# Layer norms behind two output projections: one half-split group in place of two

## The chip, the cores and the metric

The kernel is one program on one NeuronCore of a Trainium2 chip. The metric is device time in microseconds (us) of one launch. It does one inference step of a 2-layer encoder with 1024 features for 544 tokens: 512 prompt tokens and 32 sample tokens, held side by side as columns.

## The reference, cut to what matters

Each layer has four residual blocks, each followed by a layer norm over the 1024 features of a token. The two norms that matter here are the second and the third.

```python
x = layer_norm(ALPHA * x + 0.5 * swiglu(x, w_ffn1_in, w_ffn1_out), g[0], b[0])
mix = ...                       # three gated branches
x = layer_norm(ALPHA * x + mix @ w_out, g[1], b[1])
o = softmax((x @ mem_w_q) K^T / 16) V        # four heads, 256 memory tokens
x = layer_norm(ALPHA * x + o @ mem_w_o, g[2], b[2])
x = layer_norm(ALPHA * x + 0.5 * swiglu(x, w_ffn2_in, w_ffn2_out), g[3], b[3])

def layer_norm(x, g, b):
    mu = mean(x); var = mean((x - mu) ** 2)
    return (x - mu) * rsqrt(var + EPS) * g + b
```

`x @ w_out` is called `wo` in the kernel, `o @ mem_w_o` is `co`, and the outputs of the two feed-forward blocks are `f1o` and `f2o`.

## The kernel before, in words

**Layout.** Features lie on the 128 partitions in 8 chunks (`KC`), tokens on the free axis (`T` = 544, two halves of `TH` = 272). The residual stream is `Y`. A matrix product is made of three: each operand is split into a high and a low part (`XH`, `XL`; `WH`, `WL`), and PE adds high x high, high x low and low x high in PSUM. One output group is 8 input chunks x 2 halves x 3 products = 48 matmuls of 128x272; one half of a group is 24.

**Weights.** All weights stream through five slots `WR`/`WH`/`WL` in one fixed order of chunks of 512 KB (`PHASES`). SP reloads a slot when PE has released it (`w_used`), ACT copies it to `WH` (`convert`, called through `hi_to`, which converts all chunks up to a number), POOL subtracts to get `WL` (L327). So the chunk that is five further on can only be loaded and converted once a group is finished.

**Order.** Nothing is scheduled by a planner: each engine's list is written out by hand, and the engines meet at semaphores that are waited for by constant counts (`USES`, `SPLITS`, `SUMS` hold them).

**Norm behind a projection.** `proj_rest` on PE issues the groups of `wo` or `co`. After each whole group DVE adds it to `Y` and adds `Y` and its square to the running sums `YS`, `QS` (`residual`), with the square from ACT (`square`). The groups in `SPLIT` are treated by halves of the tokens: PE does their first halves, then `norm_sums` (a product of `YS` and `QS` with a matrix of ones, in full f32, two passes for each product), then `second_half`. That one starts with two of the eight input chunks of the second half, calls `norm_last(.., 0)` (ones x the split groups' own `Y` and squares, which completes the sums of the first half of the tokens), and goes on with the rest of the second halves. In the trace these are `PS<-LNT,CST` and `PS<-Y,CST`. DVE (`layer_norm`, `head`) reads the mean (L1388), squares it, forms the variance (L1350), ACT forms the reciprocal root (`rstd`), and then for each of 8 chunks DVE subtracts and scales, ACT writes `XH` and `Y`, DVE writes `XL` (`lo`).

**What follows.** The next product (`quad`, for `cq` behind `wo` and for `f2i` behind `co`) starts with four output groups at once and takes the input chunk by chunk as `XL` arrives: per chunk 9 matmuls on groups 0 to 2; after the eight chunks of the first half 24 matmuls of group 3; then the same for the second half. 192 matmuls in all. After the fourth chunk it calls `norm_last(.., 1)` for the second half of the tokens. In the same stretch ACT converts two weight chunks: one after its fourth chunk of the first half (`if c == 3 and not last: hi_to(c0 + 3)`) and one in the second half.

`f1o` and `f2o` are built in the same way by `ffn_out`, with one split group (group 7, 22 input chunks); behind `f1o` comes the quad of `win`. The change does not touch them.

Before the change `SPLIT` gives two split groups (6 and 7) to `wo` and `co`:

```python
SPLIT = [(7,), (6, 7), (6, 7), (7,)]
def second_half(l, i, parts):
    for g, (j, tiles) in enumerate(parts):
        if g == 0:
            part(l, j, of(1, tiles[:2]))
            norm_last(l, i, 0)
            tiles = tiles[2:]
        part(l, j, of(1, tiles), w_used[j % SLOTS])
```

Of the kernel before, what the change touches and what calls it, by code (L numbers as in the profile page):

```python
# [28 lines left out]
KC = D // 128  # L29
# [24 lines left out]
for _n, _c in PHASES:  # L54
# [10 lines left out]
FIRST = 3  # L65


USES = [{"f1i": 21, "f1o": 4, "win": 5, "memk": 4, "memv": 2, "wo": 3, "cq": 1, "co": 3, "f2i": 21, "f2o": 4},
        {"f1i": 21, "f1o": 3, "win": 4, "memk": 4, "memv": 2, "wo": 3, "cq": 1, "co": 2, "f2i": 21, "f2o": 3},
        {"f1i": 1, "win": 1, "cg": 4, "cq": 1, "f2i": 1}, {"f1i": 1, "win": 1, "cg": 4, "cq": 5, "co": 1, "f2i": 1}]  # L70
UBASE = [{n: sum(u[m] for m in list(u)[:list(u).index(n)]) for n in u} for u in USES]
UL = [sum(u.values()) for u in USES]


SPLIT = [(7,), (6, 7), (6, 7), (7,)]
SPLITS = [sum(len(g) for g in SPLIT[:i]) for i in range(5)]

SUMS = [sum(KC - len(g) for g in SPLIT[:i]) for i in range(5)]
# [30 lines left out]
def build(nc, io):  # L109
    with ExitStack() as ctx:  # L110
# [149 lines left out]
        def chunk_done(l, j):  # L260

            s, n = chunk_at(l, j)
            return w_used[s], n + 2
# [68 lines left out]
        def _(pe):  # L332
# [135 lines left out]
            n_of = {"f1o": 0, "wo": 1, "co": 2, "f2o": 3}  # L468
# [19 lines left out]
                        second_half(l, n_of[name], parts[1:])  # L488

            def proj_rest(l, name, n, H, Lo, start):  # L490
                for m in range(start, KC - 2):
                    b, use = pair(name, m)
                    pe.wait_ge(*freed(l, b, name, use))
                    gemm(l, CBASE[name] + m, chunk_tiles(2 * b, H, Lo))
                parts = [(CBASE[name] + m, chunk_tiles(2 * pair(name, m)[0], H, Lo)) for m in SPLIT[n_of[name]]]
                for m, (j, tiles) in zip(SPLIT[n_of[name]], parts):
                    b, use = pair(name, m)
                    pe.wait_ge(*freed(l, b, name, use))
                    part(l, j, of(0, tiles), S["half_mm"])
                norm_sums(n)  # L500
                second_half(l, n_of[name], parts)
# [7 lines left out]
            for l in range(L):  # L509
# [8 lines left out]
                win = CBASE["win"]  # L518
# [11 lines left out]
                for h in (0, 1):  # L530
                    m = mm(PS[:, 4 + h, 0:TH], SMALL[0:16, SM_WA:SM_WA + 128], GA[0:16, hs(h)], True, True)
# [3 lines left out]
                for h in (0, 1):  # L535
                    m = mm(PS[:, 6 + h, 0:TH], SEL[64:128, :], GA[64:128, hs(h)], True, True)
# [16 lines left out]
                for c in (0, 1):  # L553
                    for h in (0, 1):
                        m = mm(PS[:, 4 + 2 * c + h, 0:TH], SMALL[:, SM_PW + c * 128:SM_PW + (c + 1) * 128], UP[:, ch(c, h)],
                               True, True)
# [151 lines left out]
                for j in range(8):  # L708
                    n = l * KC + j
# [62 lines left out]
                for g in (0, 1):  # L772
                    for i in range(5):
                        n = 128 if i < 4 else NS
# [5 lines left out]
                        for e in (0, 1):  # L780
                            h = 2 * g + e
                            a = A[:, h * NP_ + i * 128:h * NP_ + (i + 1) * 128] if i < 4 else AS[0:NS, h * NS:(h + 1) * NS]
                            m = mm(PS[64 * e:64 * e + 64, bank, o:o + n], VT[0:n, i * 256 + h * 64:i * 256 + (h + 1) * 64],
                                   a, i == 0, True)
# [30 lines left out]
                for i in range(4):  # L815
                    u = i % 2
                    pe.wait_ge(*freed(l, u, "memv", i // 2))
                    for s in (0, 1):
                        w_, n = chunk_at(l, CBASE["memv"] + 2 * i + s)
# [118 lines left out]
        def _(act):  # L938
# [36 lines left out]
            for l in range(L):  # L975
# [89 lines left out]
                def proj_out(l, name, n):  # L1065
                    c0 = CBASE[name]
                    hi_to(c0 + 4)
                    for m in range(KC - 2):
                        square(n, m)
                        hi_to(c0 + m + 5)  # L1070

# [12 lines left out]
                win = CBASE["win"]  # L1084
# [260 lines left out]
        def _(ve):  # L1345
# [22 lines left out]
            def layer_norm(l, i, scale, j0, j1):  # L1368


                n = 4 * l + i
                last = n == 4 * L - 1
                first = l * SPLITS[4] + SPLITS[i]

                def residual_last(h):
                    for g, m in enumerate(SPLIT[i]):
                        if h == 0:
                            ve.wait_ge(S["half_mm"], first + g + 1)
                        else:
                            ve.wait_ge(*chunk_done(l, j0 + m if len(SPLIT[i]) == 2 else j0 + 21))  # L1380
                        settle(ve)
                        y = Yf[:, ch(m, h)]
                        stt(y, PS[:, 2 * pair(NAME[i], m)[0] + h, 0:TH], scale, y, ALU.mult, ALU.add).then_inc(S["y_last"], 1)

                def head(h):
                    ve.wait_ge(S["st_s"], 2 * n + h + 1)
                    settle(ve)
                    ve.tensor_scalar(MEAN[:, hs(h)], PS[:, 4 + 2 * h, 0:TH], 1.0 / D, None, ALU.mult)  # L1388
                    ve.drain()  # L1389
                    tt(YS[:, hs(h)], MEAN[:, hs(h)], MEAN[:, hs(h)], ALU.mult)  # L1390
                    ve.wait_ge(S["st_q"], 2 * n + h + 1)
                    settle(ve)
                    ve.drain()
                    stt(RSTD[:, hs(h)], PS[:, 5 + 2 * h, 0:TH], 1.0 / D, YS[:, hs(h)], ALU.mult,
                        ALU.subtract).then_inc(S["st_rd"], 1)
                    ve.drain()
                    ve.tensor_scalar(RSTD[:, hs(h)], RSTD[:, hs(h)], 0.0, EPS / ALPHA ** 2, ALU.max, ALU.add).then_inc(S["var"], 1)

                def sub(h, c):
                    y = Yf[:, ch(c, h)]  # L1400
                    tt(y, y, MEAN[:, hs(h)], ALU.subtract)

                def mul(h, c):
                    y = Yf[:, ch(c, h)]
                    tt(y, y, RSTD[:, hs(h)], ALU.mult).then_inc(S["ln_d"], 1)

                def lo(h, c):
                    ve.wait_ge(S["y_fin"], 16 * n + 8 * h + c + 1)
                    settle(ve)
                    tt(XL[:, ch(c, h)], Yf[:, ch(c, h)], XH[:, ch(c, h)].bitcast(F32), ALU.subtract).then_inc(S["x_ready"], 1)  # L1410

                ve.drain().then_inc(S["stats_ready"], 1)
                residual_last(0)
                head(0)
                for h in (0, 1):
                    for c in range(2):
                        sub(h, c)
                    ve.wait_ge(S["rstd"], 2 * n + h + 1)
                    settle(ve)
                    for c in range(KC):  # L1420
                        if c + 2 < KC:
                            sub(h, c + 2)
                        ve.drain()  # L1423
                        mul(h, c)
                        if c and not last:
                            lo(h, c - 1)
                        if h == 0 and c == 2:
                            residual_last(1)
                        if h == 0 and c == 5:
                            head(1)  # L1430
                    if not last:
                        lo(h, KC - 1)
# [20 lines left out]
            for l in range(L):  # L1453
# [31 lines left out]

                def proj_out(l, name, i, j1):
                    clear_sums()
                    for m in range(KC - 2):
                        ve.wait_ge(*chunk_done(l, CBASE[name] + m))
                        settle(ve)  # L1490
                        residual(l, i, m, 1.0 / ALPHA)
                    layer_norm(l, i, 1.0 / ALPHA, CBASE[name], j1)
# [612 lines left out]
```

## Time and profile before

| | |
|---|---|
| median of 3 runs | 2979.3 us (2976.28 to 2981.07) |
| the profiled execution | 2980.57 us |
| its span in the trace | 2978.8 us |
| TensorE busy | 2901.0 us, 97% |
| VectorE, ScalarE, GpSimd busy | 1046.8, 911.6, 1079.6 us |
| mean granted clock of TensorE | 0.997 |
| weights loaded | 450 chunks of 512 KB |

The span runs from the first to the last instruction in the trace, and 1.8 us of the execution lie outside it. A row of a timeline gives the start, the time taken, the engine and line, output<-inputs and the count; a bracket gives idle time of that engine just before and what ended it. The rows of PE overlap, so the time that one matmul costs is the distance between starts. L337 is the helper that issues every matmul, L940 that of every ScalarE function, L1347 and L1350 those of VectorE's two- and three-operand operations.

### The profile page before, as it was taken

The page shows a single profiled execution, that of the slowest core. Times are in us where ns is not written, and L with a number is a line of the kernel's source. Part 1 is how long each engine was busy: PE and PEld are TensorE (multiplying, and loading weights), DVE is VectorE, ACT ScalarE, POOL GpSimd, SP SyncE. Part 2 cuts the span into 40 slices and gives each one's busy share as a digit, 9 for nine tenths or more (in the row PEclk, how much of TensorE's full clock was granted, in tenths as well). Part 3 has the DMA queues.
Part 4 walks back from the last instruction along what each step waited for, and adds up shares of the span by engine and source line. Part 5 has one row for each costly group of instructions (what it writes and reads, how often), then busy time and mean ns, then how long its engine had stood idle before and what let it go on. Part 6 is the DMA issues. An engine that isn't in the chain of part 4 may idle for free.

```text
span 2978.8 us, 53268 instructions
## 1 busy us (share of the span) xinstructions
PE 2901.0 (97%) x22374; PEld 2778.6 (93%) x22374; DVE 1046.8 (35%) x1851; ACT 911.6 (31%) x1398; POOL 1079.6 (36%) x451
## 2 busy tenths in 40 slices
PE   8999999999999999999999999999999999999997
PEld 8999998699998899999999999986999988999997
DVE  3111245643435561111241112465435264511113
ACT  3222243422334252222242222434223342422222
POOL 3433423034362234433334334331343622344331
PEclk9999999999999999999999999999999999999999
DMA  4222223022252122222222222220222511222221
GB/s 151 85 90 86 86 65 104 22 80 86 93 198 71 43 75 89 84 88 89 86 82 85 89 87 86 81 80 29 80 88 95 194 64 50 79 85 85 91 86 66
DMA packets 75702, 257.04 MB, mean 86 GB/s; under 512 B 10704, under 2 KB 15696, under 8 KB 74256
## 3 DMA queue, kind: packets, MB, share of 16 engines
q1 hardware_dynamic: 67376, 239.55, 24.9%
q10 hardware_dynamic: 8160, 15.05, 1.4%
q8 instruction: 131, 2.15, 0.3%
q14 instruction: 35, 0.29, 0.0%
HBM read 246.70 MB, written 7.87 MB: 85 GB/s over the span
## 4 chain that ended last, share of the span: by engine, by line
PE 86%; DVE 6%; ACT 3%; DVEq 2%; issue 1%; ACTq 1%; DMA 0%; SPq 0%; PEldq 0%
PE PS L337 85%; DVE Y L1347 1%; ACT Y L940 1%; DVE XL L1347 1%; ACT XH L940 1%; ACT WH L940 1%; DVEq L1423 1%; DMA WR<-in_w 0%; ACT LNT L940 0%; DVE P L1657 0%; PE PS L607 0%; ACTq L1185 0%; DVEq L1389 0%; DVE LNT L1347 0%; DVE BL L1347 0%
## 5 line engine op out<-in xcount | busy, mean ns | idle before, releaser
L327 POOL TENSOR_TENSOR WL<-WR,WH 128x1024 fp32r<-128x1024 f32 x445 | 1074.7, 2420 | 1841.7 <-ACT WH L940 1841.5
L337 PE MATMUL PS<-XH,WH 128*128 128x272 f32 x4192 | 923.7, 292 | 36.8 <-DVE XL L1347 24.2
L337 PE MATMUL PS<-XL,WH 128*128 128x272 f32 x4192 | 911.1, 288 | 0.0
L337 PEld LDWEIGHTS PS<-XH,WH 128*128 128x128 f32 x4192 | 674.5, 188 | 57.4 <-DVE XL L1347 37.1
L940 ACT ACTIVATE WH<-WR 128x1024 fp32r<-128x1024 f32 x450 | 474.4, 1057 | 716.8 <-DMA WR<-in_w 712.0
L337 PEld LDWEIGHTS PS<-XL,WH 128*128 128x128 f32 x4192 | 675.5, 189 | 0.0
L337 PE MATMUL PS<-XH,WL 128*128 128x272 f32 x4192 | 649.3, 288 | 0.0
L337 PEld LDWEIGHTS PS<-XH,WL 128*128 128x128 f32 x4192 | 575.0, 188 | 0.0
L1347 DVE TENSOR_TENSOR LNT<-LNT,PS 128x544 f32<-128x544 f32 x88 | 63.4, 721 | 793.2 <-PE PS L337 758.9
L940 ACT ACTIVATE LNT<-PS 128x544 f32<-128x544 f32 x138 | 86.0, 623 | 703.3 <-PE PS L337 703.2
L337 PE MATMUL PS<-HL,WH 128*128 128x272 f32 x1408 | 299.1, 289 | 0.0
L337 PE MATMUL PS<-HH,WH 128*128 128x272 f32 x1408 | 298.8, 288 | 0.0
L337 PEld LDWEIGHTS PS<-HH,WH 128*128 128x128 f32 x1408 | 225.9, 189 | 0.3
L337 PEld LDWEIGHTS PS<-HL,WH 128*128 128x128 f32 x1408 | 224.6, 188 | 0.3
L1350 DVE SCALAR_TENSOR_TENSOR Y<-PS,Y 128x544 f32<-128x544 f32 (+1 forms) x76 | 47.9, 634 | 447.6 <-PE PS L337 447.4
L337 PE MATMUL PS<-HH,WL 128*128 128x272 f32 x1408 | 197.3, 288 | 0.0
L337 PEld LDWEIGHTS PS<-HH,WL 128*128 128x128 f32 x1408 | 184.6, 188 | 0.0
L1347 DVE TENSOR_TENSOR Y<-Y,LNT 128x272 f32<-128x272 f32 x256 | 110.3, 446 | 14.7 <-ACT LNT L940 4.2
L940 ACT ACTIVATE LNT<-LNT 128x272 f32<-128x272 f32 (+3 forms) x64 | 36.5, 570 | 172.5 <-DVEq L1740 116.4
L1347 DVE TENSOR_TENSOR LNT<-LNT 128x544 f32<-128x544 f32 (+3 forms) x76 | 79.6, 1047 | 27.6 <-ACT LNT L940 25.4
L1347 DVE TENSOR_TENSOR XL<-Y,XH 128x272 fp32r<-128x272 f32 x128 | 75.4, 596 | 36.0 <-ACT Y L940 29.5
L940 ACT ACTIVATE XH<-Y,SMALL 128x272 fp32r<-128x272 f32 x112 | 68.4, 610 | 62.5 <-DVE Y L1347 60.2
(225 smaller groups left out, 2848.4 us busy)
## 6 DMA issues: line engine op xcount, KB each, us to landing
WR<-in_w SPq DMA_DIRECT2D x450, 512.0 KB, 3.5
Y<-in_x ACTq DMA_DIRECT2D x4, 544.0 KB, 8.6
MRAW<-in_mem ACTq DMA_DIRECT2D x2, 1024.0 KB, 4.9
MKs<-in_memk_in ACTq DMA_DIRECT2D x2, 1024.0 KB, 6.7
MVs<-in_memv_in ACTq DMA_DIRECT2D x2, 1024.0 KB, 8.8
out_mem_k<-MKp ACTq DMA_DIRECT2D x2, 1024.0 KB, 6.3
out_mem_v<-MVp ACTq DMA_DIRECT2D x2, 1024.0 KB, 8.4
out_y<-Y SPq DMA_DIRECT2D x3, 544.0 KB, 3.0
```

The source lines that it names most:

```text
L327: pool.tensor_tensor(WL[s][:, :], WR[s][:, :], WH[s][:, :].bitcast(F32), ALU.subtract).then_inc(lo_ready[s], 1)
L337: return pe.matmul(out, lhsT, rhs, start=start, stop=stop, skip_group_check=True)
L940: return act.activation(out, in_, func, **kw)
L1347: return ve.tensor_tensor(out, a, b, op)
L1350: return ve.scalar_tensor_tensor(out, a, sc, b, op0, op1)
L1423: ve.drain()
```

## The change

Group 6 of `wo` and `co` is now a whole group, and only group 7 is done by halves. `USES` counts one more whole use of a bank for each, the loops over whole groups on the three engines run to `KC - len(SPLIT[..])`, and the choice between the two ways to find group 7's last chunk is now made by the index of the norm.

```diff
--- before.py
+++ after.py
@@ -65,14 +65,14 @@
 FIRST = 3
 
 
-USES = [{"f1i": 21, "f1o": 4, "win": 5, "memk": 4, "memv": 2, "wo": 3, "cq": 1, "co": 3, "f2i": 21, "f2o": 4},
-        {"f1i": 21, "f1o": 3, "win": 4, "memk": 4, "memv": 2, "wo": 3, "cq": 1, "co": 2, "f2i": 21, "f2o": 3},
+USES = [{"f1i": 21, "f1o": 4, "win": 5, "memk": 4, "memv": 2, "wo": 4, "cq": 1, "co": 3, "f2i": 21, "f2o": 4},
+        {"f1i": 21, "f1o": 3, "win": 4, "memk": 4, "memv": 2, "wo": 3, "cq": 1, "co": 3, "f2i": 21, "f2o": 3},
         {"f1i": 1, "win": 1, "cg": 4, "cq": 1, "f2i": 1}, {"f1i": 1, "win": 1, "cg": 4, "cq": 5, "co": 1, "f2i": 1}]
 UBASE = [{n: sum(u[m] for m in list(u)[:list(u).index(n)]) for n in u} for u in USES]
 UL = [sum(u.values()) for u in USES]
 
 
-SPLIT = [(7,), (6, 7), (6, 7), (7,)]
+SPLIT = [(7,), (7,), (7,), (7,)]
 SPLITS = [sum(len(g) for g in SPLIT[:i]) for i in range(5)]
 
 SUMS = [sum(KC - len(g) for g in SPLIT[:i]) for i in range(5)]
@@ -488,7 +488,7 @@
                         second_half(l, n_of[name], parts[1:])
 
             def proj_rest(l, name, n, H, Lo, start):
-                for m in range(start, KC - 2):
+                for m in range(start, KC - len(SPLIT[n_of[name]])):
                     b, use = pair(name, m)
                     pe.wait_ge(*freed(l, b, name, use))
                     gemm(l, CBASE[name] + m, chunk_tiles(2 * b, H, Lo))
@@ -1065,7 +1065,7 @@
                 def proj_out(l, name, n):
                     c0 = CBASE[name]
                     hi_to(c0 + 4)
-                    for m in range(KC - 2):
+                    for m in range(KC - len(SPLIT[n])):
                         square(n, m)
                         hi_to(c0 + m + 5)
 
@@ -1377,7 +1377,7 @@
                         if h == 0:
                             ve.wait_ge(S["half_mm"], first + g + 1)
                         else:
-                            ve.wait_ge(*chunk_done(l, j0 + m if len(SPLIT[i]) == 2 else j0 + 21))
+                            ve.wait_ge(*chunk_done(l, j0 + m if i in (1, 2) else j0 + 21))
                         settle(ve)
                         y = Yf[:, ch(m, h)]
                         stt(y, PS[:, 2 * pair(NAME[i], m)[0] + h, 0:TH], scale, y, ALU.mult, ALU.add).then_inc(S["y_last"], 1)
@@ -1485,7 +1485,7 @@
 
                 def proj_out(l, name, i, j1):
                     clear_sums()
-                    for m in range(KC - 2):
+                    for m in range(KC - len(SPLIT[i])):
                         ve.wait_ge(*chunk_done(l, CBASE[name] + m))
                         settle(ve)
                         residual(l, i, m, 1.0 / ALPHA)
```

PE, end of `wo` in layer 0: behind the first half of group 7 (`WL_59`, the slot of group 7; `WH_57`/`WL_56` are the slot of group 6), before:

```order
L337 MATMUL PS<-MXH,WL_59 128x272 x8
L337 MATMUL PS<-LNT,CST 128x272 x4
L337 MATMUL PS<-MXH,WH_57 128x272
L337 MATMUL PS<-MXL,WH_57 128x272
L337 MATMUL PS<-MXH,WH_57 128x272
L337 MATMUL PS<-MXL,WH_57 128x272
L337 MATMUL PS<-MXH,WL_56 128x272 x2
L337 MATMUL PS<-Y,CST 128x272 x2
L337 MATMUL PS<-LNT,CST 128x272 x2
```

and now:

```order
L337 MATMUL PS<-MXH,WL_59 128x272 x8
L337 MATMUL PS<-LNT,CST 128x272 x4
L337 MATMUL PS<-MXH,WH_60 128x272
L337 MATMUL PS<-MXL,WH_60 128x272
L337 MATMUL PS<-MXH,WH_60 128x272
L337 MATMUL PS<-MXL,WH_60 128x272
L337 MATMUL PS<-MXH,WL_59 128x272 x2
L337 MATMUL PS<-Y,CST 128x272
L337 MATMUL PS<-LNT,CST 128x272
```

The two input chunks ahead of the sums are now of group 7, and each completion of the sums has one product (two passes) for `Y` and one for the squares where it had two. Of the second halves behind it 18 matmuls are left where 42 stood.

ACT, same place (`WR_52` and `WR_55` are the raw slots of the next two chunks to convert, `LNT<-Y` is a square):

```order
 L940 ACTIVATE LNT<-Y 128x544
 L940 ACTIVATE WH_54<-WR_52 128x1024
+L940 ACTIVATE LNT<-Y 128x544
+L940 ACTIVATE WH_57<-WR_55 128x1024
 L1040 ACT_TABLE_LOAD
-L940 ACTIVATE LNT<-Y 128x272 x2
...
-L940 ACTIVATE WH_57<-WR_55 128x1024
+L940 ACTIVATE LNT<-Y 128x272
```

The conversion of `WR_55`, the chunk five behind group 6, moves from behind the fourth chunk of the norm's first half to ahead of the table load, and a square of a whole group comes ahead of it.

DVE, same place (`Y<-PS,Y` adds a group to the residual, `LNT<-LNT,Y` and `LNT<-LNT` add to the sums):

```order
 L1347 TENSOR_TENSOR LNT<-LNT,Y 128x544
 L1347 TENSOR_TENSOR LNT<-LNT 128x544
-L1350 SCALAR_TENSOR_TENSOR Y<-PS,Y 128x272 x2
...
+L1350 SCALAR_TENSOR_TENSOR Y<-PS,Y 128x544
+L1347 TENSOR_TENSOR LNT<-LNT,Y 128x544
+L1347 TENSOR_TENSOR LNT<-LNT 128x544
+L1350 SCALAR_TENSOR_TENSOR Y<-PS,Y 128x272
```

One whole residual with its two sums is added, and one of two half residuals goes here and another in the middle of the norm's first half. The lists of POOL and SP are the same as before.

## Rows read from the trace of the kernel before

**Rows 1.** The page: busy time of TensorE, and the chain of waits by engine.
```profile
PE 2901.0 (97%) x22374; PEld 2778.6 (93%) x22374; DVE 1046.8 (35%) x1851; ACT 911.6 (31%) x1398; POOL 1079.6 (36%) x451
...
PE 86%; DVE 6%; ACT 3%; DVEq 2%; issue 1%; ACTq 1%; DMA 0%; SPq 0%; PEldq 0%
```

**Rows 2.** Waits of TensorE: us in total, times, longest us.
```profile
PE PS L337 <- DVE XL L1347: 24.2, 32, 1.3
...
PE PS L337 <- DVE MKp L1858: 5.7, 2, 3.0
```

**Rows 3.** Timeline of PE, end of `co`, layer 0: start us, us, what, count.
```profile
1061.41 0.28 PE L337 MATMUL PS<-OH,WH 128*128 128x272 f32 x1
...
1067.44 2.00 PE L337 MATMUL PS<-LNT,CST 128*128 128x272 f32 x8
...
1071.66 0.49 PE L337 MATMUL PS<-OH,WH 128*128 128x272 f32 x1
...
1077.13 0.34 PE L337 MATMUL PS<-XH,WH 128*128 128x272 f32 x1
...
1108.52 0.41 PE L337 MATMUL PS<-XH,WH 128*128 128x272 f32 x2
```

**Rows 4.** Timeline of DVE, same place: the last whole group's squares added.
```profile
1063.41 0.71 DVE L1347 TENSOR_TENSOR LNT<-LNT 128x544 f32<-128x544 f32 x1
```

**Rows 5.** Timeline of ACT, same place: conversions, table load, square.
```profile
1059.37 1.06 ACT L940 ACTIVATE WH<-WR 128x1024 fp32r<-128x1024 f32 x1 [2.22 <-DMA WR<-in_w]
...
1065.19 1.06 ACT L940 ACTIVATE WH<-WR 128x1024 fp32r<-128x1024 f32 x1 [2.00 <-DMA WR<-in_w]
...
1066.27 1.28 ACT L1040 ACT_TABLE_LOAD   x1
...
1067.56 0.43 ACT L940 ACTIVATE LNT<-Y 128x272 f32<-128x272 f32 x1
```

**Rows 6.** Timeline of PE, norm behind `f1o`, layer 0.
```profile
407.46 2.00 PE L337 MATMUL PS<-LNT,CST 128*128 128x272 f32 x8
...
410.06 0.62 PE L337 MATMUL PS<-Y,CST 128*128 128x272 f32 x2
...
410.51 0.62 PE L337 MATMUL PS<-LNT,CST 128*128 128x272 f32 x2
...
416.68 0.36 PE L337 MATMUL PS<-XH,WH 128*128 128x272 f32 x1 [0.28 <-DVE XL L1347]
...
422.01 0.62 PE L337 MATMUL PS<-Y,CST 128*128 128x272 f32 x2
...
447.74 0.41 PE L337 MATMUL PS<-XH,WH 128*128 128x272 f32 x2
```

**Rows 7.** Timeline of DVE, norm behind `f1o`, layer 0.
```profile
410.84 0.44 DVE L1388 TENSOR_SCALAR LNT<-PS 128x272 f32<-128x272 f32 x1 [2.62 <-PE PS L337]
...
411.36 0.44 DVE L1347 TENSOR_TENSOR LNT<-LNT 128x272 f32<-128x272 f32 x1
...
411.88 0.44 DVE L1350 SCALAR_TENSOR_TENSOR LNT<-PS,LNT 128x272 f32<-128x272 f32 x1
...
420.27 0.44 DVE L1347 TENSOR_TENSOR XL<-Y,XH 128x272 fp32r<-128x272 f32 x1
...
422.24 1.86 DVE L1347 TENSOR_TENSOR XL<-Y,XH 128x272 fp32r<-128x272 f32 x1 [0.66 <-ACT Y L940]
...
424.03 0.43 DVE L1388 TENSOR_SCALAR LNT<-PS 128x272 f32<-128x272 f32 x1
```

**Rows 8.** Timeline of ACT, norm behind `f1o`: a conversion inside the first half.
```profile
420.03 1.05 ACT L940 ACTIVATE WH<-WR 128x1024 fp32r<-128x1024 f32 x1
```

**Rows 9.** Timeline of POOL, same place: the subtraction behind it.
```profile
421.15 2.65 POOL L327 TENSOR_TENSOR WL<-WR,WH 128x1024 fp32r<-128x1024 f32 x1 [12.35 <-ACT WH L940]
```

**Rows 10.** Windows: stretch, length, busy (x) per engine, PEclk, DMA, GB/s.
```profile
826.00:830.00 4.00, 4.00 (x37) 4.00 (x36) 3.13 (x3) 0.66 (x1) 1.20 (x1) 1.00 0.58 141
...
834.00:838.00 4.00, 3.75 (x18) 3.75 (x19) 0.52 (x2) 2.19 (x3) 3.63 (x2) 0.57 0.87 278
```


## The prediction

> **What bounds the kernel now.** I read the page first. TensorE is busy 97% of the span and carries 86% of the chain of waits [rows 1], so time changes only where PE is made to wait or is relieved of work that nothing else was hiding. The list of PE's waits comes second: the most frequent one is for `XL`, 24.2 us in 32 waits, none over 1.3 us [rows 2]. These are the quads behind the norms. I then went to one of the four places that the change touches, the end of `co` in layer 0; the other three look alike.
>
> There, group 5 ends and the first halves begin at 1061.41. The ones-products (`norm_sums`) start at 1067.44, the part behind the completed sums at 1071.66, the quad at 1077.13 without a wait, and the quad's 192 matmuls are through at 1108.52 [rows 3]. The quad takes 31.4 us. Its matmuls alone would take less: 48 matmuls from 1061.41 to 1067.44 are 0.126 us each, so 192 are 24.1 us, plus 8 passes of ones. At 0.225 us each (rows 6: 410.51 - 410.06 for two) they are 1.8 us. So 5.5 us are waits for the norm's chain on DVE and ACT. **The norm's chain sets this stretch, not PE.** What is saved on PE inside it is worth nothing, and what moves the start of the chain moves everything behind it.
>
> **Best row for the new order: the norm behind `f1o`,** which already has one split group. I count from the start of `norm_sums`. There the quad ends 40.28 us later (447.74 - 407.46) [rows 6]; behind `co` it is 41.08 us (1108.52 - 1067.44) [rows 3].
>
> **The change, part by part, for one of the four places.**
>
> *Start of the sums: +3.02.* Before, 48 matmuls (two first halves) lie between the end of group 5 and `norm_sums`: 6.03 us [rows 3]. Now it is 48 for group 6 whole and 24 for the first half of group 7: 72 x 0.1256 = 9.05 us. The number of matmuls is the same; 24 of them move from behind the sums to ahead of them, where they cover nothing of the chain.
>
> *One split group fewer in the sums and in the chain: -0.80.* Eight passes of ones and two half additions on DVE go; the row of `f1o` against that of `co` prices all this together: 41.08 - 40.28.
>
> *Whole residual of group 6: 0.* The sums of the last whole group were ready at 1064.12 (1063.41 + 0.71), 2.71 us after the group's end [rows 4]; the cover is now the first half of group 7, 3.02 us. It just fits. If it does not, PE waits by the difference, up to 0.6.
>
> *The moved conversion, in the first half: -1.24.* In `f1o` it runs at 420.03 [rows 8] and its subtraction on POOL from 421.15 for 2.65 us, to 423.80 [rows 9]. The fifth `XL`, started at 422.24, takes 1.86 us instead of 0.44, so the mean of the second half is read only at 424.03 [rows 7]. With both gone, DVE would be held by PE instead: the ones-products with `Y` start at 422.01, and in the first half the mean is read 0.78 after them (410.84 - 410.06) [rows 6, 7], so at 422.79. I let the rest follow by 1.24 us.
>
> *The moved conversion, ahead of the table load: +0.25.* It needs its chunk, which SP loads when group 6 ends. Conversions begin 3.78 us after a group's end (1065.19 - 1061.41) [rows 3, 5], thus 0.76 after the new `norm_sums`. With 1.08 to the table load and 1.29 to the square [rows 5] the square is ready at 3.56; PE would want it at 3.05 (410.51 - 407.46) and then has the variance ready in time or 0.1 late. POOL subtracts from 1.88 to 4.28, across the squaring of the mean that starts at 3.90 (411.36) [rows 7]. By the `XL` row, which ended 0.30 after POOL did, it ends at 4.58, and the variance starts at 4.66 instead of 4.42: +0.24. Conversions jitter by some 0.2 us (1059.37 to 1065.19 against a group of 6.03) [rows 5], so 0.1 to 0.6.
>
> The long `XL` row and the POOL row end together within 0.30 us [rows 7, 9]. The Trainium skill (SBUF — State Buffer, on the port pair that DVE and GpSimd share) says that whichever of a DVE operation with two SBUF inputs and a GpSimd operation starts first holds the pair for its whole instruction and the other fully blocks. By that rule this part stays at +0.24; without it there would be nothing but the late square, +0.1.
>
> The square starts 0.01 us after the table load ends (1066.27 + 1.28, 1067.56) [rows 5]. The Trainium skill (ScalarE: Activation LUTs, What ACT_TABLE_LOAD costs) adds a drain of about 1.38 us to every switch. By it the square would be that much later and the four places some 4 us dearer; the row shows no such gap, so I take none.
>
> *Sum of one place:* 3.02 - 0.80 - 1.24 + 0.25 = **+1.23 us**, four times 4.9 us.
>
> **The new wait and TensorE's clock.** PE now has 18 matmuls behind the completed sums. 42 took 5.47 us (1071.66 to 1077.13) [rows 3], 0.33 of it at the start, so 18 take 2.5. It is done about 6.6 us after `norm_sums` started; the first `XL` comes at 9.2 (416.68 - 407.46) plus 0.25. PE stands idle some 2.8 us, four times, where it did not wait before. All of that is inside the sum above. But the two waits of this length that the trace has (MKp, 5.7 us in two, the longest 3.0) [rows 2] end the granted clock: after the first, the stretch 834 to 838 has a clock of 0.57 on average and 18 matmuls where 826 to 830 had 37 [rows 10], so part of it ran at 1.2 GHz and not 2.4. Nineteen matmuls of 0.108 us (4.00 / 37) are missing, 2.05 us, 0.25 of it idle: a fall costs PE 1.8 us. In the quad's first four chunks PE has some slack: 36 matmuls are 4.5 us, and they take 5.33 (416.68 to 422.01) [rows 6]. So at most 1.0 us of a fall reaches the end. The waits under 1.3 us seem to leave the clock alone: over the span its mean is 0.997. With 2.8 us between these rows I expect a fall at two of four places, 0.75 each: **+1.5 us**; bounds 0 and 4.0.
>
> **Sum: 4.9 + 1.5 = +6.4 us.** Against the profiled execution (2980.57) that is 2987.0; this one lay 1.3 us above the median, and against the median of 2979.3 I say **2985.7 us**. 0.2%, about what a measurement of this kernel can tell from no change, is 6.0 us, so the forecast sits at that edge.
>
> **Rivals.**
>
> *PE was the bound (faster).* If the chain had slack against PE in the quads, the 8 passes less in each place would count in full: 4 x 1.8 = 7.2 us, 2972. This decides from the point where the first `XL` arrives before PE is through its second halves, which needs the chain to be over 2.8 us shorter than in `f1o`. For it: PE is 97% busy. Against it: 5.5 us of waits in this quad [rows 3] and a wait of 0.28 already in front of `f1o`'s quad [rows 6]. 5%.
>
> *The early conversion gives nothing back.* The second half's chain may be held by something that the late conversion did not delay. Then a place costs 3.02 - 0.80 + 0.25 = 2.5 us: +9.9, with the clock +11.4, 2989 to 2991. 10%.
>
> *A fall of the clock at all four places, or the sums or the conversion late.* +4.9 + 4.0 = 8.9, 2988.2. For it: the two nearest waits, 2.7 and 3.0 us, both led to a fall. 17%.
>
> *No fall at all.* PE does a little work around the wait, and 2.8 may be too short. +4.9 or somewhat less, 2984. 20%. The change does what it says: the lists of instructions show it.
>
> **Chances and range.** The forecast has 48%; its own spread is +4.5 to +8. Of it, 30 points lie above 6.0 us and 18 below. Slower by over 0.2%: 30 + 17 + 7 of the third rival's 10 = 54%, the other 3 for a run that measures low; same: 18 + 20 + 3 = 41%; faster 5%. The range from 2981.0 (no fall, and the small terms at their low ends, and a run like the lower half of those shown) to 2990.5 leaves out the faster case and the dearest end.
>
> **What would show it.** Right: behind `wo` and `co` a wait of PE for `XL` of 2.5 to 3.2 us ahead of the quad; `norm_sums` 9.05 us after the end of group 5; the conversion ahead of the table load; the fifth `XL` at 0.44 us; the quad's end 39.3 us after `norm_sums` and 48.3 after group 5's end (before 47.1); a clock under 1.0 in the quad at some places. Wrong: a quad that ends under 47 us after group 5 (PE was the bound), a mean of the second half read as late as before (rival two), or a wait of PE ahead of `norm_sums`.

## The result, and the profile after

| | before | the change |
|---|---|---|
| median | 2978.39 us (2976.03 to 2981.07, 12 runs) | 2986.02 us (2984.71 to 2991.41, 12 runs) |
| the profiled execution, its span | 2980.57, 2978.8 us | 2985.4, 2983.6 us |
| mean granted clock | 0.997 | 0.995 |

The ratio is 1.0029, 95% interval 1.002 to 1.0038: slower by 6.0 to 11.3 us, and by 7.6 us from median to median. The forecast was 6.4 us slower, 2985.7.

The page of the changed kernel, its lines of busy time and the shares of the chain of waits:

```profile
PE 2894.8 (97%) x22342; PEld 2773.9 (93%) x22342; DVE 1048.3 (35%) x1855; ACT 912.6 (31%) x1394; POOL 1080.6 (36%) x451
...
PE 87%; DVE 6%; ACT 3%; DVEq 2%; issue 1%; ACTq 1%; DMA 0%; SPq 0%; PEldq 0%
```

Against [rows 1] PE issues 32 matmuls fewer and is busy 6.2 us less, in a span that is 4.8 us longer. It is idle 11.0 us more. That is the first thing to see: PE got less work and the kernel got slower. PE's waits say for whom (waited for: total us, times, longest):

```profile
PE PS L337 <- DVE XL L1347: 34.0, 30, 3.2
...
PE PS L337 <- DVE MKp L1858: 5.3, 2, 2.6
PE PS L337 <- ACT LNT L940: 3.3, 6, 0.9
```

The waits for `XL` have grown from 24.2 us, none over 1.3, to 34.0 with the longest of 3.2 [rows 2]. Next, the place that the prediction worked out, `co` in layer 0. PE in the timeline of the changed kernel (columns as in rows 3):

```profile
1061.50 0.41 PE L337 MATMUL PS<-OH,WH 128*128 128x272 f32 x2
...
1070.55 2.00 PE L337 MATMUL PS<-LNT,CST 128*128 128x272 f32 x8
...
1073.14 0.62 PE L337 MATMUL PS<-Y,CST 128*128 128x272 f32 x2
1074.11 0.72 PE L337 MATMUL PS<-LNT,CST 128*128 128x272 f32 x2 [0.35 <-ACT LNT L940]
1074.47 0.49 PE L337 MATMUL PS<-OH,WH 128*128 128x272 f32 x1
...
1079.94 0.36 PE L337 MATMUL PS<-XH,WH 128*128 128x272 f32 x1 [2.85 <-DVE XL L1347]
...
1085.61 0.62 PE L337 MATMUL PS<-Y,CST 128*128 128x272 f32 x2
...
1110.08 0.41 PE L337 MATMUL PS<-XH,WH 128*128 128x272 f32 x2
```

`norm_sums` starts 9.05 us behind the end of group 5 (1070.55 - 1061.50) and shows no wait ahead of it: the whole residual of group 6 fitted under the first half of group 7. The quad starts behind a wait of 2.85 us, where it had none [rows 3], and is through 39.53 us after `norm_sums` (before 41.08).

ACT and POOL there, in the same timeline (two engines, one view each):

```profile
1071.26 1.06 ACT L940 ACTIVATE WH<-WR 128x1024 fp32r<-128x1024 f32 x1 [1.94 <-DMA WR<-in_w]
1072.34 1.28 ACT L1040 ACT_TABLE_LOAD   x1
1073.63 0.43 ACT L940 ACTIVATE LNT<-Y 128x272 f32<-128x272 f32 x1
```

```profile
1072.39 2.37 POOL L327 TENSOR_TENSOR WL<-WR,WH 128x1024 fp32r<-128x1024 f32 x1 [3.65 <-ACT WH L940]
```

The conversion starts 0.71 us after `norm_sums` (expected 0.76), stands ahead of the table load, and POOL works until 1074.76. DVE there:

```profile
1073.92 0.44 DVE L1388 TENSOR_SCALAR LNT<-PS 128x272 f32<-128x272 f32 x1 [2.61 <-PE PS L337]
1074.44 0.62 DVE L1347 TENSOR_TENSOR LNT<-LNT 128x272 f32<-128x272 f32 x1
1075.14 0.44 DVE L1350 SCALAR_TENSOR_TENSOR LNT<-PS,LNT 128x272 f32<-128x272 f32 x1
1075.67 0.30 DVE L1397 TENSOR_SCALAR LNT<-LNT 128x272 f32<-128x272 f32 x1
...
1085.11 0.44 DVE L1347 TENSOR_TENSOR XL<-Y,XH 128x272 fp32r<-128x272 f32 x1
1086.38 0.44 DVE L1388 TENSOR_SCALAR LNT<-PS 128x272 f32<-128x272 f32 x1 [0.83 <-PE PS L337]
```

The squaring of the mean takes 0.62 instead of 0.44 and ends at 1075.06, 0.30 after POOL. The Trainium skill (SBUF — State Buffer, SBUF: two separate sides, on the port pair that DVE and GpSimd share) has the second of two such operations wait for the first's end; these rows agree. The fifth `XL` takes 0.44 where it took 1.86 behind `f1o` [rows 7], and behind it DVE is now held by PE.

The table load ends at 1073.62 and the square starts at 1073.63. The Trainium skill (ScalarE: Activation LUTs, What ACT_TABLE_LOAD costs) counts about 1.38 us of drain on top of the load at every switch of set. As in [rows 5], none is seen here: 0.02 us of idle time ahead of the load (1071.26 + 1.06, 1072.34) and 0.01 behind it.

TensorE's clock in the four quads, PE's first chunks behind the new wait, in the order `wo` 0, `co` 0, `co` 1, `wo` 1 (stretch, its length, then busy us and count of PE, PEld, DVE, ACT, POOL, granted clock, DMA share, GB/s):

```profile
928.60:932.00 3.40, 3.40 (x16) 3.40 (x17) 3.12 (x9) 2.59 (x6) 0.00 (x0) 0.52 0.00 0
1080.00:1083.40 3.40, 3.23 (x24) 3.01 (x25) 3.17 (x9) 2.79 (x6) 0.00 (x0) 1.00 0.03 11
2559.50:2562.90 3.40, 3.40 (x19) 3.40 (x18) 3.18 (x9) 3.17 (x7) 0.00 (x0) 0.57 0.02 5
2408.00:2411.40 3.40, 3.23 (x24) 3.00 (x25) 3.17 (x9) 2.79 (x6) 0.00 (x0) 1.00 0.04 16
```

At two of the four the granted clock is 0.52 and 0.57, so mostly 1.2 GHz, with 16 and 19 matmuls where the others have 24.

**The same measure at every place and for every kernel**, for the comparisons below: us from the start of `norm_sums` to the start of the matmul behind the quad (1110.08 - 1070.55 at `co` 0). A star marks a fall of the clock in the quad's first half.

| kernel | `wo` 0 | `co` 0 | `wo` 1 | `co` 1 |
|---|---|---|---|---|
| before | 41.23 | 41.08 | 41.16 | 41.09 |
| the change | 40.45* | 39.53 | 39.42 | 39.99* |
| the change again | 40.27* | 39.61 | 40.02* | 39.33 |
| e1, sums late, chain as before | 41.21 | 41.95* | 41.14* | 41.06 |
| e2, late conversion | 40.62* | 40.95* | 40.29* | 40.74* |
| e5, conversion behind the square | 40.73* | 41.23* | 41.60* | 40.30* |
| e4, filled wait | 39.56 | 40.60 | 39.32 | 39.35 |
| e11, filled wait again | 39.51 | 40.11 | 39.26 | 39.23 |
| e6, no lead | 40.46 | 40.31 | 40.41 | 40.31 |
| e7, first half first | 40.05 | 40.05 | 40.12 | 40.07 |
| e8, e7's order in the change | 39.61 | 39.56 | 39.15 | 39.21 |
| e9, e7 with the half residual later | 39.39 | 39.40 | 39.49 | 39.38 |

With 3.02 us for the later start, the change costs 2.24, 1.47, 1.28 and 1.92 at the four places, 6.9 us. In the profiled pair the rest of the kernel gave 2.1 us back in stretches that the change leaves alone (0.68 of it before the first `f1o` norm), so the spans differ by 4.8 only; the medians differ by 7.6.

Each row of the table is one profiled launch, and its time can lie well off the median of its kernel: e1's took 2995.15 us, the longest of five, e3's 2980.20, the shortest of eleven. The places are compared with each other, the times by their medians.

### The profile page after: what moved, and what is told of

Read it like the earlier page. It is cut to its first block, busy times and chain, and to the rows that moved or that the text cites. A ratio compares the mean times of both kernels' runs of the same rounds, so it can differ in the third digit from the quotient of the medians.

```text
span 2983.6 us, 53204 instructions
## 1 busy us (share of the span) xinstructions
PE 2894.8 (97%) x22342; PEld 2773.9 (93%) x22342; DVE 1048.3 (35%) x1855; ACT 912.6 (31%) x1394; POOL 1080.6 (36%) x451
## 4 chain that ended last, share of the span: by engine, by line
PE 87%; DVE 6%; ACT 3%; DVEq 2%; issue 1%; ACTq 1%; DMA 0%; SPq 0%; PEldq 0%
PE PS L337 86%; DVE Y L1347 1%; DVE XL L1347 1%; ACT Y L940 1%; ACT XH L940 1%; ACT WH L940 0%; DVEq L1423 0%; DMA WR<-in_w 0%; ACT LNT L940 0%; DVE P L1657 0%; DVE LNT L1347 0%; PE PS L607 0%; ACTq L1185 0%; DVE BL L1347 0%; DVEq L1842 0%
## 5 line engine op out<-in xcount | busy, mean ns | idle before, releaser
L1347 DVE TENSOR_TENSOR Y<-Y,LNT 128x272 f32<-128x272 f32 x256 | 108.4, 439 | 14.3 <-ACT LNT L940 4.2
L1347 DVE TENSOR_TENSOR LNT<-LNT 128x544 f32<-128x544 f32 (+3 forms) x80 | 87.5, 1093 | 26.0 <-ACT LNT L940 23.3
```

Source lines behind the costliest of these rows:

```text
L1347: return ve.tensor_tensor(out, a, b, op)
```

## The experiments

My theory was the prediction's: the later start and the new wait cost 3.02 us a place, three smaller terms give part of it back, and the clock adds some. The rivals: it is the wait itself, not the start, that costs; the early conversion is what hurts; the clock is what hurts. Each kernel's time stands beside runs of the kernel before on the same chip.

### The late start alone (e1)

```diff
+                part(l, parts[0][0], of(1, parts[0][1]), w_used[parts[0][0] % SLOTS])
                 norm_sums(n)
-                second_half(l, n_of[name], parts)
+                second_half(l, n_of[name], parts[1:])
```

The kernel before, but the second half of group 6 goes ahead of the sums.

> The kernel before, both groups still by halves, but the second half of group 6 is issued ahead of the ones-products instead of behind them; number of products, residuals and conversions as before. Theory (the start of the sums sets the end of the quad): the sums start 3.02 us later behind wo and co, everything behind shifts with them, 41.0 us from the sums to the quad's end as before: 4 x 3.0 = +12 us against before, 2990.4; PE waits about 2.9 us ahead of each of the four quads, and a fall of the clock there costs nothing, since the fifth XL is held longer anyway. Rival (the loss comes from the form of group 6: the whole residual, the early conversion, the missing cover of one product): about as before, 2978.4 to 2981.

Measured: 2989.62 us (5 runs) against 2979.01, ratio 1.0034 [1.0021, 1.0048]: +10.6. PE waits 2.83 us ahead of each of the four quads, and three quads are as long as before within 0.03. So the 3.02 us count in full, four times, and nothing else is needed for a slowdown: the change without what it gives back. The fall at `wo` 1 cost nothing. The fourth place, `co` 0, lost 0.87 to a fall that lasted twice as long (granted clock 0.50 and 0.51 in the two stretches of 3.4 us from 1082.0 on; at `wo` 1 0.50 and 0.99 from 2416.5 on). I had not expected any fall to reach the end.

This trace also holds a fall that I did not ask for, in the quad behind `f1o`, in code that e1 leaves as it was. PE there, and the windows around it:

```profile
426.17 0.40 PE L337 MATMUL PS<-XH,WH 128*128 128x272 f32 x1 [1.27 <-DVE XL L1348]
```

```profile
424.00:426.00 2.00, 0.90 (x8) 0.68 (x6) 1.74 (x5) 0.20 (x1) 0.00 (x0) 1.00 0.00 0
426.30:429.70 3.40, 3.40 (x17) 3.40 (x18) 2.35 (x7) 2.38 (x6) 0.00 (x0) 0.54 0.00 0
430.00:433.40 3.40, 3.40 (x29) 3.40 (x29) 2.17 (x7) 3.28 (x6) 1.13 (x1) 1.00 0.00 0
```

The clock is full before the wait of 1.27 us, 0.54 behind it, and full again: 17 matmuls where 29 fit. A wait under 1.3 us, of the kind that the quads of all norms had all along, can be followed by a fall. The same place has a fall in five more traces, one of them that of the change again, and none in the traces of the kernel before and the change.

### The conversion back in its old place (e2)

```diff
-                        hi_to(c0 + m + 5)
+                        hi_to(min(c0 + m + 5, c0 + 10))
```

The change, but ACT converts that chunk in the first half of the norm again.

> The changed kernel with the conversion of the chunk behind group 6 put back behind the fourth chunk of the norm. Theory: the table load and square are early again, the variance of the first half comes 0.25 to 0.6 us sooner, but the fifth XL takes 1.9 us and the mean of the second half is read 16.56 us after the sums start instead of 15.3 to 15.8 without a fall of the clock; the quad ends 40.2 us after the sums start, as behind f1o. Against before 4 x (3.02 - 0.80) = +8.9, 2987.3, and falls of the clock hide under the late fifth XL. Rival (the moved conversion gives nothing back in the first half): quads end 39.3 after the sums or earlier, 2984 to 2985, faster than the change by 1 to 1.4.

Measured: 2989.46 us (5 runs) against 2979.01, ratio 1.0037 [1.0023, 1.005]: +10.5, 3.4 above the change. DVE at `wo` 1:

```profile
2417.64 1.88 DVE L1347 TENSOR_TENSOR XL<-Y,XH 128x272 fp32r<-128x272 f32 x1 [0.65 <-ACT Y L940]
2419.44 0.43 DVE L1388 TENSOR_SCALAR LNT<-PS 128x272 f32<-128x272 f32 x1
```

The fifth `XL` is long again and the mean is read right behind it, 16.56 us after the sums (2419.44 - 2402.88) as behind `f1o`, and 15.70 in the change. The early conversion is therefore a gain, not the cost. The undisturbed comparison is about as large: `wo` 1 takes 40.29 us, where the falls reached nothing, against 39.42 in the change. All four quads had a fall. It reached nothing at `wo` (`wo` 0 is 0.33 above `wo` 1, but its first `XL` already came 0.35 later) and 0.45 to 0.66 at `co`, where I had expected all of them hidden; the two at `co` are again the ones that lasted twice as long.

This run against e1 also shows the term that the prediction took from `f1o`: both start the sums late and convert late, and differ in whether group 6 is split. At `wo` 1 the second mean is read 17.37 us after the sums in e1, as before the change, and 16.56 here: 0.81 us.

### One projection only (e3)

```diff
-SPLIT = [(7,), (7,), (7,), (7,)]
+SPLIT = [(7,), (7,), (6, 7), (7,)]
```

The change for `wo` only, with the count of whole uses in `USES` to match.

> The change for wo alone; co keeps two groups by halves. Theory: each place costs for itself, 1.2 us and 0.8 more where the clock falls: two places cost half of the change, +3.0 to +4.5 against before, 2981.4 to 2982.9; behind co the sums-to-quad-end time is 41.0 as before. Rival (the places are linked through the weight slots or the clock, or one of them carries it all): 0 or the whole 7.6 us.

Measured: 2983.99 us (11 runs) against 2979.01, ratio 1.0018 [1.0009, 1.0027]: +5.0. The places with `co` are as before, those with `wo` cost 2.30 and 2.07, both with a fall, 4.4 together. The cost goes by places. I had expected 3.0 to 4.5 us, falls included.

### The wait filled with matmuls (e4, and again as e11)

```diff
+                if fill is not None:
+                    for _ in range(20):
+                        mm(PS[:, 0, 0:TH], WH[j0 % SLOTS][:, 0:128], fill[:, 0:TH], True, True)
```

The change, with 20 matmuls ahead of the quads behind `wo` and `co`; what they write is overwritten by the quad's first product. The rest of the edit hands `fill` (`MXH` or `OH`) through `quad` and `ffn_in`. The 20 end 0.20 to 0.59 us before the quad starts, so only the clock can profit.

> The changed kernel with 20 more matmuls (2.5 us, their output overwritten by the quad's first product) in the wait ahead of the quads of cq and f2i. Theory: the clock stays at 2.4 GHz there, the mean of the second half is never read later than 15.9 us after the sums start, and the two falls at 0.8 us that the changed kernel had are gone: -1.6 us against the change, 2984.4. Rival (a fall costs nothing, the chain of the norm hides it): no difference, 2986.0. Third: the added matmuls end behind the first XL and cost up to 0.3 at each of the four places, 2987.

> e4_fill unchanged, beside the change on one chip. Theory: no fall of the clock in the quads of cq and f2i, 0.8 us less than the change for each of its falls, so -0.8 to -3 us against e10_change_again. Rival: no difference in time although the falls are gone.

> The changed kernel unchanged, on the same chip as e11_fill_again: 2986, with one to four falls of the clock in the quads of cq and f2i, each with the mean of the second half read 0.8 us later.

Measured: e4 2986.65 us (11 runs) against 2979.01, ratio 1.0022 [1.0013, 1.0031]. On another chip e11 2985.94 (11 runs), 1.0022 [1.0013, 1.0031], and the change again 2986.53 (8 runs), 1.003 [1.002, 1.0041], both against 2978.93. The windows of e11 over the four places:

```profile
928.00:931.40 3.40, 2.81 (x23) 2.58 (x22) 2.40 (x7) 2.13 (x4) 0.00 (x0) 1.00 0.50 157
1080.00:1083.40 3.40, 3.19 (x25) 2.96 (x24) 2.74 (x8) 2.25 (x5) 0.00 (x0) 1.00 0.45 154
2409.00:2412.40 3.40, 3.18 (x25) 2.96 (x25) 2.63 (x7) 2.13 (x4) 0.00 (x0) 1.00 0.43 152
2560.00:2563.40 3.40, 3.16 (x25) 2.94 (x25) 2.74 (x7) 2.13 (x4) 0.00 (x0) 1.00 0.50 154
```

No fall at 8 of 8 places; the change has two of four in each of its two traces. In the table of places a filled one takes 39.23 to 39.56 where the conversion was in time, and the same place with a fall 39.99 to 40.45: a fall there costs some 0.6 to 0.9 us. In both runs `co` 0 had a late conversion (40.60, 40.11), which hides part of the gain. In the time of the kernel it stays unresolved. I had expected 1.6 us less than the change from e4, and it measured 0.6 more; from e11 I had expected 0.8 to 3 less, and it was 0.6 less, with overlapping intervals.

### The conversion behind the square (e5)

```diff
                     square_last(j, 0)
+                    if j in (1, 2):
+                        hi_to(c0 + 3)
                     rstd(0)
```

The change, with the conversion between the first half's square and the reciprocal root (and, as in e2, taken out of the loop over whole groups). The square is early this way, and POOL's subtraction runs across the squaring of the mean for longer.

> The changed kernel with the conversion of the chunk behind group 6 between the square of group 7's first half and the reciprocal root, so that table load and square are early (square at 0.8 us after the sums start instead of 3.1 to 3.3). Theory (the squaring of the mean waits for POOL's subtraction): the subtraction runs from 2.3 to 4.7 us after the sums start, the squaring of the mean ends 0.3 behind it, the operation after the variance (L1397) starts at 5.6 instead of 5.1 to 5.3, and a place costs 0.3 to 0.5 more: +1.5 us against the change, 2987.5. Rival (the late square is what costs): L1397 at 4.95 as behind f1o, -1.0 us, 2985.

Measured: 2991.46 us (5 runs) against 2979.32, ratio 1.0039 [1.0025, 1.0053]: +12.1, 3 more than the 9.1 that I expected. POOL and DVE at `co` 0:

```profile
1073.73 2.37 POOL L327 TENSOR_TENSOR WL<-WR,WH 128x1024 fp32r<-128x1024 f32 x1 [3.98 <-ACT WH L940]
```

```profile
1075.37 1.02 DVE L1349 TENSOR_TENSOR LNT<-LNT 128x272 f32<-128x272 f32 x1
1076.48 0.44 DVE L1352 SCALAR_TENSOR_TENSOR LNT<-PS,LNT 128x272 f32<-128x272 f32 x1
```

POOL ends at 1076.10, DVE's operation at 1076.39, 0.29 later; it took 1.02 us instead of 0.44, although the square it has nothing to do with was early. So the small loss in the change comes from the blocked squaring and not from a late square. The waits ahead of the quads grew to 3.86 to 4.21 us, and all four quads had a fall.

Two of these falls lasted longer, and this trace shows what that costs. Behind `wo` 1 and `co` 1 the wait (3.86 us) and the end of the fourth `XL` (13.82 us after the sums) are the same. Windows over the two quads, `wo` 1 first:

```profile
2411.70:2415.10 3.40, 3.37 (x15) 3.40 (x16) 3.17 (x9) 2.79 (x6) 0.00 (x0) 0.50 0.00 0
2415.10:2418.50 3.40, 3.40 (x19) 3.40 (x19) 1.73 (x5) 2.32 (x5) 0.00 (x0) 0.59 0.00 0
2564.90:2568.30 3.40, 3.40 (x16) 3.40 (x17) 3.18 (x9) 2.79 (x6) 0.00 (x0) 0.54 0.00 0
2568.30:2571.70 3.40, 3.40 (x27) 3.28 (x26) 1.69 (x6) 2.25 (x4) 0.00 (x0) 1.00 0.02 5
```

The second mean is read 17.89 us after the sums at `wo` 1 and 16.59 at `co` 1, and the places end at 41.60 and 40.30. The longer fall costs 1.3 us more than the shorter one. It is a part of the 3 us that my sum missed.

### Without the lead tiles (e6), and the first half first (e7)

```diff
                     if g == 0:
-                        part(l, j, of(1, tiles[:2]))
                         norm_last(l, i, 0)
-                        tiles = tiles[2:]
+                        norm_sums(4 * l + i, (1,))
```

Both from the kernel before, for all eight norms. e6 only takes away the two lead tiles. e7 (shown; `norm_sums` gets an argument with the halves, and its first call is for half 0 alone) also puts the sums of the second half of the tokens behind `norm_last(.., 0)`. If the start of the chain is what counts, both must gain.

> The kernel before, where the two input chunks of the second half ahead of the completed sums (6 matmuls, 0.96 us) go behind them, in all eight norms. Same instructions. Theory (the start of the norm's chain sets the end of each quad): the mean is read 0.96 us sooner (2.4 after the sums start behind f1o, 2.9 behind wo and co) and each of seven quads ends 0.96 us sooner, and the end of the kernel too: -7.7 us against before, 2971. Rival (PE is the bound, or the chain is held later by something else such as the conversion): no change, 2979.

> As e6_no_lead, and the ones-products of the running sums are split: those of the first half of the tokens, then its completion, then those of the second half. Same instructions. Theory: the mean is read 1.68 us sooner than before (1.7 us after the sums start behind f1o, 2.1 behind wo and co), seven quads end 1.7 us sooner, the kernel's end 1.5: -13 us against before, 2966. PE then starts the quads without a wait and has 5 us of waits less in them. Rival (the chain is held later): between 0 and -8.

Measured: e6 2973.97 us (11 runs) against 2979.32, ratio 0.9985 [0.9976, 0.9994]: -5.4, where I had expected -7.7. The first mean is read 0.76 us sooner and not 0.96, since six matmuls 0.1256 us apart are 0.75; the seven places gain 0.75 to 0.80 each. e7 2972.1 (11 runs), ratio 0.9977 [0.9968, 0.9986]: -7.2, where I had expected -13. The chain does start earlier in e7, and the first `XL` comes 1.68 us sooner behind `wo` and `co`; but the places gain only 1.0 to 1.2. DVE says why:

```profile
1074.37 0.44 DVE L1349 SCALAR_TENSOR_TENSOR Y<-PS,Y 128x272 f32<-128x272 f32 x1 [0.57 <-PE PS L337]
```

In the middle of the norm's first half DVE now waits for PE to finish the second half of group 7: the chain has got ahead of the matmuls that were to run beside it. That wait was not in my sum.

### The two together (e8)

The change with e7's order.

> The changed kernel with the same order of the sums as e7_first_half_first. Theory: behind wo and co the square comes only at 3.1 us after the sums start (conversion and table load ahead of it) and the squaring of the mean waits for POOL until 4.5, so these four places gain next to nothing; only f1o, f2o and the end gain, 3 x 1.7 + 1.5 = 6.6 us against the change: 2979.5, and the change's loss against the same kernel with two split groups grows from 7.6 to some 14 us. Rival (the four places gain as all others): 2973.

Measured: 2980.44 us (11 runs), ratio 1.0008 [0.9999, 1.0017] against 2979.32; 8.3 above e7, about the gap of 7.6 that the change opens in the old order. I had expected 14, from a gain of e7 that did not come in full. The time itself, expected at 2979.5, came within 1 us, but partly by luck: the norms behind `f1o` and `f2o` gained 1.1 us each and not 1.7, and two of the four places gained 0.8 where their falls were gone. The waits of PE ahead of the quads are down to 1.15 to 1.51 us, and no quad had a fall. PE at `wo` 1:

```profile
2397.56 1.64 PE L337 MATMUL PS<-LNT,CST 128*128 128x272 f32 x6 [2.01 <-ACT LNT L939]
```

DVE there:

```profile
2396.22 2.25 DVE L1346 TENSOR_TENSOR LNT<-LNT 128x272 f32<-128x272 f32 x1
2398.56 0.44 DVE L1349 SCALAR_TENSOR_TENSOR LNT<-PS,LNT 128x272 f32<-128x272 f32 x1
```

The square of group 7 is now what PE waits for, behind conversion and table load, and the squaring of the mean takes 2.25 us instead of 0.44. It ends at 2398.47, 0.29 after POOL's subtraction (2395.84 + 2.34), and the variance starts right behind it. By PE's row alone it could have started at 2398.34 (0.78 after the product with the squares, as for the mean), so the blocked squaring ends last, by 0.2 us. The early conversion, a gain in the change, holds the chain in this order by both ways.

### The half residual one chunk later (e9)

```diff
-                        if c == 2:
+                        if c == 3:
                             square_last(j, 1)
...
-                        if h == 0 and c == 2:
+                        if h == 0 and c == 3:
                             residual_last(1)
```

e7, with DVE's additions for the second half of the tokens moved one chunk back, to clear the wait that e7 showed.

> As e7_first_half_first, and the half residual of the second half of the tokens, with its square, goes behind the fourth chunk of the norm instead of the third. In e7 the first XL came 1.68 us sooner than before but the fourth only 1.12 sooner, because DVE waits between them for PE's second halves, which end 9 us after the sums start as ever. Theory: that wait goes, the fourth XL comes 1.6 us sooner than before, and each of seven quads ends another 0.5 us sooner: -3.5 us against e7, 2968.6. Rival (the ones-products of the second half, which PE issues behind its fourth chunk, then hold the mean): no gain, 2972.

Measured: 2964.33 us (2963.75 to 2966.18, 5 runs) against 2978.93, ratio 0.9955 [0.9941, 0.9969]: -14.6, and 7.8 below e7 where I had expected 3.5. DVE at `co` 0, and PE's waits for `XL` over the kernel:

```profile
1070.69 0.78 DVE L1349 SCALAR_TENSOR_TENSOR Y<-PS,Y 128x272 f32<-128x272 f32 x2
...
1072.60 3.15 DVE L1346 TENSOR_TENSOR Y<-Y,LNT 128x272 f32<-128x272 f32 x2
1075.68 0.43 DVE L1346 TENSOR_TENSOR XL<-Y,XH 128x272 fp32r<-128x272 f32 x1
1076.03 0.43 DVE L1387 TENSOR_SCALAR LNT<-PS 128x272 f32<-128x272 f32 x1
```

```profile
PE PS L337 <- DVE XL L1346: 18.5, 18, 1.3
```

The additions run without a wait. The second mean is read 15.71 us after the sums, 16.37 in e7 and 17.38 before. The blocked operation has not gone, it has moved: two subtractions now take 3.15 us beside POOL instead of the `XL` behind them (at `wo` 0 it is still the `XL`, with 1.80 us). Against the kernel before, the four places gain 6.9 us, the three behind `f1o` and `f2o` 5.0, and the kernel's last norm 0.9. This version beats both kernels.

## Why the prediction held, and where it did not, point by point

**PE is not the bound in these stretches: shown.** The change took 6.2 us of work from PE and cost time; e1 took none and cost 10.6; e6 and e7 took none and gained. The rival that expected a faster kernel had it that the first `XL` comes before PE is through; PE is through 2.8 to 3.2 us before it can start the quad. Before the change the two were about even: the quad starts 9.69 us after the sums without a wait, and 9.66 behind a wait of 2.83 in e1, where PE had nothing left to do.

**Start of the sums, +3.02: right.** 9.05 us in the rows, and e1 prices it alone: 12.1 from the four starts, +10.6 measured, with 6.3 to 14.3 as the interval.

**One split group fewer, -0.80, and the whole residual, 0: they fit.** No wait stands ahead of `norm_sums`, and e2 against e1 gives 0.81 for the first term.

**The conversion out of the first half, -1.24: right.** Behind `f1o` the second mean is read 3.31 us after the fourth `XL` is done, at the undisturbed places of the change 2.06 and 2.07, so 1.24. e2 puts it back and the time goes up by 3.4; by its row of places 3.2. The rival in which it gives nothing back is out.

**The conversion ahead of the table load, +0.25: right.** L1397 stands 4.95 us after the sums behind `f1o`, and 5.21, 5.12, 5.32 and 5.09 in the change: +0.14 to +0.37, 0.24 on average. e5 shows the cause.

**The clock: right in number and size for the change, wrong in its premise and in its limit.** The prediction had two of four places at 0.75. There were two of four, in both traces. At these four places, and at the two of e3, the second mean is read 2.85 to 2.88 us after the fourth `XL` instead of 2.06, so a fall cost 0.79 to 0.82. The number was partly luck. The twelve launches of the change had mean clocks from 0.991 to 0.996, and the two slowest (2991.4 us) the lowest. Behind waits of 2.83 to 4.21 us e1 had 2 of 4, e3 2 of 2, e2 and e5 4 of 4. Nor does a wait of this length always bring a fall. The waits ahead of `MKp` in layers 0 and 1, from which I had taken it, are 3.03 and 2.63 us long in the trace of the change again, and the clock stayed at 1.00 behind both.

The sentence that waits under 1.3 us seem to leave the clock alone is false: I had drawn it from the span's mean of 0.997, an average over 2979 us that cannot show single falls. Last, "at most 1.0 us of a fall reaches the end" is wrong. It was worked out from one fall of the shorter kind. At `wo` 1 of e5 the clock stayed low for twice as long, and the second mean came 4.07 us after the fourth `XL`, 2.0 more than the 2.06 of an undisturbed place. The change had no such fall in its two traces.

**The sum.** The two undisturbed places came to 1.47 and 1.28 instead of 1.23, the four to 6.9 us instead of 6.4, and the medians to 7.6. One more row has no term: in the kernel's last norm the second mean is read 12.29 us after the sums, before 12.04. It is 12.28 to 12.30 as well in e2 to e5, in e10 and in e11, and 12.04 to 12.05 in e1 and in e6 to e8. Why is open; it is 0.25 us at the very end. So rows of what the change touches, and of this norm, hold 7.2 us. In the profiled pair 2.4 of them came back elsewhere, all but 0.2 ahead of the sums of `wo` 0; that is scatter between two launches (the profiled one of the kernel before lay 2.2 above its median), and the interval of 6.0 to 11.3 is wider than what is left.

My sums for experiments missed more than the one for the change. In e7 a wait of DVE for PE took the place of what was removed, in e8 DVE's block beside POOL; in e2 and e5 it was in part the clock, in e6 a matmul priced too high. Why e9 gained 7.8 over e7 and not 3.5 is located only in part: its places with `wo` and `co` gain 0.6 to 0.7 each over e7, those behind `f1o` and `f2o` 0.5, the last norm 0.9, 5.1 in all; the two ran on different chips.

## What to carry to other kernels

Where an engine waits for a chain in each stage, the moment at which the chain can start is worth more than the work that is saved on that engine: count what is issued ahead of the start, for it covers nothing. When a chain is started earlier, look on its own engines for what it will now outrun, and move that too: the reorder alone gave 7.2 us, with the half residual moved by one chunk as well 14.6. And a price is best read from a stage of the same kernel that already has the new form, here `f1o`, which gave the terms -0.80 and -1.24.

## What was unexpected of the hardware

- TensorE's clock fell behind a wait of only 1.27 us (0.54 over 3.4 us, 17 matmuls where 29 fit), and at other places with waits of 2.83 to 2.86 us, and once of 3.03, it did not. The length of the last wait alone does not tell.
- A fall takes 5 to 8 of 24 matmuls from a stretch of 3.4 us at the new places, and 0.8 us reached the end: PE had slack against the chain in the first four chunks. Where the clock stayed low for twice as long, up to 2.0 us did.
- A DVE operation with two SBUF inputs that meets a subtraction on POOL ends 0.29 to 0.30 us after it: 0.62, 1.02, 1.88 and 2.25 us for one that takes 0.44 alone. Moving it away moves the block to its neighbour (e9, 3.15 us for two).
